# Rotating the query and key tiles with a TensorE product instead of row-swapping DMAs

## The diff under test

The four DMAs per tile go. TensorE multiplies the normalized tile t-2 with the constant matrix `rotate` (a permutation with signs) into a new PSUM tile `prt`, behind product t and the sums of t-1. VectorE multiplies `prt` by `sin`, whose table has no signs any more. In each turn VectorE now rotates tile t-2 before it evacuates tile t; it did so last before.

```diff
+        t2 = s.sb("nq_t2", [P, COLS])
...
+        prt = s.ps("nq_prt", [P, 2, 512])
-        swapped = s.sb("nq_swapped", [P, 2, COLS])
...
-            def swap_rows(t):
-                sp.wait_ge(normed, t + 1)
-                for q in range(4):
-                    src, dst = (slice(32 * v, 32 * (v + 1)) for v in (q, q ^ 1))
-                    sp.dma_start(swapped[dst, t % 2, :], n[src, t % 2, :]).then_inc(swap_landed[t % 2], 16)
...
                 w.load_piece(sp, t // 2, t % 2)
-                if 0 <= t - 5 < NR:
-                    swap_rows(t - 5)
...
                         mm.then_inc(summed, 1)
+                    if u in rotate:
+                        pe.wait_ge(normed, t - 1)
+                        for m, part in enumerate(HALF_PARTS):
+                            mm = pe.matmul(prt[:, m, 0:HALF], c["rotate"][:], n[:, u, part], start=True, stop=True)
+                        mm.then_inc(turned, 1)
...
-            def rotate_tile(t, u, i):
+            def rotate_tile(t, u):
                 dve.wait_ge(normed, t + 1)
                 dve.tensor_tensor(at(qk, t), n[:, u, :], c["cos"][:], ALU.mult).then_inc(times_cos, 1)
-                dve.wait_ge(swap_landed[u], 64 * i)
-                dve.tensor_tensor(swapped[:, u, :], swapped[:, u, :], c["sin"][:], ALU.mult).then_inc(times_sin, 1)
+                dve.wait_ge(turned, t + 1)
+                dve.tensor_tensor(halves(t2[:]), prt[:, :, 0:HALF], halves(c["sin"][:]), ALU.mult).then_inc(times_sin, 1)
                 dve.wait_ge(times_sin, t + 1)
-                dve.tensor_tensor(at(qk, t), at(qk, t), swapped[:, u, :], ALU.add).then_inc(rotated, 1)
+                dve.tensor_tensor(at(qk, t), at(qk, t), t2[:], ALU.add).then_inc(rotated, 1)
...
                     t = i * 2 + u
+                    if u in rotate:
+                        rotate_tile(t - 2, u)
                     evacuate(i, u, qk, t)
                     if u in norm:
                         norm_tile(t - 1, 1 - u)
-                    if u in rotate:
-                        rotate_tile(t - 2, u, i)
...
-        "cos": np.cos(ang).astype(f), "sin": (np.where(i % HD < HD // 2, -1, 1)[:, None] * np.sin(ang)).astype(f),
+        "cos": np.cos(ang).astype(f), "sin": np.sin(ang).astype(f),
```

More of the change, by code:

```diff
@@ L1323, in project_nsa @@
         pss = s.ps("nq_pss", [P, 2, 512])
-        swapped = s.sb("nq_swapped", [P, 2, COLS])
[L1325 to L1328, removed]
+        prt = s.ps("nq_prt", [P, 2, 512])
+        evacuated, stored, squared, summed, logged, scaled, normed, turned = (s.sem("nq_" + x) for x in (
+            "evacuated", "stored", "squared", "summed", "logged", "scaled", "normed", "turned"))
         times_cos, times_sin, rotated, tables_landed = (s.sem("nq_" + x) for x in (
@@ L1409, in _ @@
         def _(dve):
-            dve.memset(swapped[0:1, 0, 0:1], 0.0).then_inc(evacuated, 2)
+            dve.memset(t2[0:1, 0:1], 0.0).then_inc(evacuated, 2)
             dve.wait_ge(tables_landed, 16 * len(tables))
```

## The program it belongs to

```python
def rmsnorm(x, g):
    y = xf * lax.rsqrt(jnp.mean(xf * xf, axis=-1, keepdims=True) + EPS)
    return (y * g.astype(jnp.float32)).astype(x.dtype)

def rope(x, pos):
    ...
    x1, x2 = xf[..., :half], xf[..., half:]
    return jnp.concatenate([x1 * cos - x2 * sin, x2 * cos + x1 * sin], axis=-1).astype(x.dtype)

    q = rope(rmsnorm(q.reshape(b, length, NSA_HEADS, NSA_HEAD_DIM), w['nsa_q_norm']), pos)
    ...
    sk = rope(rmsnorm(sk, w['nsa_k_norm'][1]), pos)
    wk = rope(rmsnorm(wk, w['nsa_k_norm'][2]), pos)
```

## The kernel as it stood

| | |
|---|---|
| time, median of 3 runs | 1750.35 us (1740.93 to 1750.86) |
| the profiled execution's own time | 1740.93 us |
| its span | 1739.0 us |
| mean granted TensorE clock | 0.974 |
| PE busy | 1634.0 us (94%) |
| DVE, ACT, POOL busy | 962.3, 701.4, 682.9 us |
| the products of this stage (nq_pp) | 960 matmuls, first at 560.7 us, last at 686.6 us |
| summing matmuls of this stage (nq_pss) | 48, from 572.4 to 646.1 us |
| swapping DMAs of this stage | 48 issues, from 576.7 to 651.7 us |

### Profiler output for the unedited kernel

How to read it: one execution, slowest core, us unless ns; L and a number is a source line. 1 busy time by engine, 2 the same in 40 slices (tenths; PEclk the granted TensorE clock), 3 DMA queues, 4 the chain that set the end, 5 groups by cost and what they waited for, 6 DMA issues and landing times. The chain is left out here.

```text
span 1739.0 us, 33511 instructions
## 1 busy us (share of the span) xinstructions
PE 1634.0 (94%) x12964; PEld 1485.1 (85%) x12964; DVE 962.3 (55%) x1526; ACT 701.4 (40%) x1401; POOL 682.9 (39%) x376
## 2 busy tenths in 40 slices
PE   6999998887999999979998999999999999999999
PEld 5999996556899998546666899988799999999999
DVE  4577676997511463167773355533164688888200
ACT  4333336886511431245554324334323444444221
POOL 2334345985444333034444340012243444444443
PEclk9999998988999999979999999999999999999999
DMA  4222334552223554123003325445323222222233
GB/s 141 86 80 89 96 109 167 204 190 105 78 92 95 187 158 128 53 83 137 1 1 94 138 86 182 170 139 209 150 96 136 85 97 85 96 87 91 85 95 117
DMA packets 62845, 196.33 MB, mean 113 GB/s; under 512 B 7748, under 2 KB 20548, under 8 KB 59332
## 3 DMA queue, kind: packets, MB, share of 16 engines
q1 hardware_dynamic: 61444, 192.97, 33.2%
q10 hardware_dynamic: 1312, 2.14, 0.4%
HBM read 173.95 MB, written 22.14 MB: 113 GB/s over the span
## 5 line engine op out<-in xcount | busy, mean ns | idle before, releaser
L271 POOL TENSOR_TENSOR mm_ring<-mm_raw,mm_ring 128x1024 fp32r<-128x1024 f32 x153 | 376.1, 2459 | 689.7 <-ACT mm_ring L244 550.5
L244 ACT CAST mm_ring<-mm_raw 128x1024 fp32r<-128x1024 f32 x160 | 167.8, 1049 | 489.4 <-PE up_pp L283 229.1
L283 PE MATMUL up_pp<-h,mm_ring 128*128 128x260 f32 x2112 | 254.6, 283 | 2.6 <-DVE h L3087 2.0
L283 PEld LDWEIGHTS up_pp<-h,mm_ring 128*128 128x128 f32 x2112 | 254.0, 188 | 3.0 <-issue 3.0
L283 PE MATMUL ssd_pp<-h,ssd_ring 128*128 128x260 f32 x1872 | 227.6, 284 | 3.0 <-POOL ssd_ring L271 3.0
L283 PEld LDWEIGHTS ssd_pp<-h,ssd_ring 128*128 128x128 f32 x1872 | 227.0, 190 | 3.2 <-issue 3.2
L271 POOL TENSOR_TENSOR ssd_ring<-mixed,ssd_ring 128x1024 fp32r<-128x1024 f32 x41 | 99.4, 2425 | 166.3 <-ACT ssd_ring L244 150.4
L283 PE MATMUL up_pp<-act_t,mm_ring 128*128 128x260 f32 x1056 | 127.2, 282 | 2.6 <-POOL mm_ring L271 2.6
L283 PEld LDWEIGHTS up_pp<-act_t,mm_ring 128*128 128x128 f32 x1056 | 127.0, 188 | 2.8 <-issue 2.8
L283 PE MATMUL nq_pp<-h,mm_ring 128*128 128x260 f32 x960 | 119.9, 285 | 1.5 <-DVE nq_swapped L1410 1.5
L283 PEld LDWEIGHTS nq_pp<-h,mm_ring 128*128 128x128 f32 x960 | 117.1, 188 | 2.4 <-DVE nq_swapped L1410 1.7
(11 more groups left out here) (416 smaller groups left out, 2862.3 us busy)
## 6 DMA issues: line engine op xcount, KB each, us to landing
mm_raw<-in_w_up SPq DMA_DIRECT2D x44, 512.0 KB, 3.7
mixed<-in_w_ssd SPq DMA_DIRECT2D x41, 512.0 KB, 3.5
mem_ring<-in_mem_kv SPq DMA_DIRECT2D x16, 1024.0 KB, 5.7
mm_raw<-in_w_ssd_merge SPq DMA_DIRECT2D x24, 512.0 KB, 3.5
mm_raw<-in_w_mkv_qm SPq DMA_DIRECT2D x24, 512.0 KB, 3.6
mm_raw<-in_w_qk SPq DMA_DIRECT2D x20, 512.0 KB, 4.3
sc_seg<-cum_rows SPq DMA_DIRECT2D x16, 512.0 KB, 4.7
mixed<-in_ssd_state SPq DMA_DIRECT2D x16, 512.0 KB, 3.9
```

The source lines that it names most:

```text
L244: act.copy(self.ring[:, b % 2, 0], self.raw[:, b % 2]).then_inc(self.high, 1)
L271: pool.tensor_tensor(self.ring[:, u, 1], self.raw[:, u], self.ring[:, u, 0].bitcast(F32), ALU.subtract).then_inc(self.low, 1)
L283: last = pe.matmul(out(n), self.ring[:, b % 2, wn, k], x[:, xn, chunk + k, part], start=start and k == 0 and wn + xn == 0, stop=stop and k ...
```

## Expected

TensorE was taken as the bound, busy all 14.00 us of the stretch. 1750.35 us plus 6.4 us for the rotation gave 1756.8 us, put at 1756 us because one earlier run lay at 1740.93 us; range 1745 to 1762.

## Measured

The edit cost 0.64% of the run time.

The changed kernel takes 1757.45 us (median of 6 runs, 1754.87 to 1758.95) where the kernel before, run beside it, takes 1744.91 us (6 runs, 1740.93 to 1750.86). The two medians lie 12.5 us apart. The ratio, which goes by the means of the runs, is 1.0064 with a 95% interval of 1.0043 to 1.0086; on 1744.91 us that is 11.2 us more, between 7.5 and 15.0. The profiled execution took 1755.12 us, its span is 1753.0 us and the granted TensorE clock 0.972 on the mean.

The account below looks back on a forecast made before the run.

Parts of the forecast that it names:

- the removed DMAs: In this stage, VectorE waited for them once, for 0.5 us; removing them was counted as costing nothing on this path.
- VectorE's new order: In each turn of the stage, 2.1 us after the rotation's matmul; slot wanted some 6 us later, so nothing added.
- the rival by which the late evacuation would expose 2.1 us twelve times: Evacuation holds TensorE in each turn: 25 us more, 1782 us; strongest way to slower by over 1%, chance 0.05.
- the price of the matmuls: On TensorE in this stage, two fp32 matmuls per tile: 12 x 0.53 = 6.4 us added, all exposed.

## Afterwards

### Why the prediction was right, and where a term was too small

**What happened.** The change made the kernel 11.2 us slower (7.5 to 15.0) because it put two fp32 matmuls more per tile on TensorE, which was full in this stage: 10.4 us of it are seen there, the stage's products taking 136.3 instead of 125.9 us. With these matmuls alone added to the kernel before, the stage took the same 136.3 us; with them alone taken out of the changed kernel, it took 126.0 us and the kernel ran at 1.0003 (0.9990 to 1.0015) of the kernel before.

**Right: the removed DMAs were worth nothing.** The prediction read one wait of 0.5 us for the swapping DMAs in the whole stage and counted nothing for them. The changed kernel without its matmuls, which has lost the DMAs too, is no faster than the kernel before.

**Right: VectorE's new order costs nothing.** The evacuation now stands behind the rotation, and starts 4.2 us after the sums behind its product began instead of 0.3 us. The prediction held that its slot is wanted only a product later, and so it was: what VectorE has to do behind the rotation's matmuls took 2.9 us, not the 2.1 us forecast, as the addition took 1.59 us instead of 0.70, and ended 4.2 us before TensorE wanted the slot. With VectorE's old order put back in the changed kernel, the stage took 136.2 us. So the rival by which the late evacuation would expose 2.1 us twelve times, for 1782 us, did not come about.

**Mis-sized: the price of the matmuls.** The prediction took a turn, from the start of one product to the start of the next, of 6.65 us, subtracted the 6.12 us that the row of the product shows, and had 0.53 us for a pair of fp32 matmuls, 6.4 us in all. Measured, a pair costs 0.86 to 0.87 us and all twelve 10.4 us. The step that failed is the subtraction: 6.65 us is a distance between starts, but 6.12 us ends with the modelled end of the last matmul, which lies over the beginning of the next group. Where products follow each other with nothing between, in the last seven tiles of the stage in the kernel before, the last start comes 40.4 us after the first of 336, so a product takes 5.8 us, and 6.65 - 5.8 = 0.85 us was there to be read in the profile before. The starts inside a turn of the changed kernel say the same: the sums, a pair of the same kind, begin 0.87 us ahead of the rotation.

**What makes such a pair dear.** In the trace an fp32 matmul stands as two instructions, and the four of a pair are 0.87 / 4 = 0.22 us apart, where those of the product (fp32r, of the same 260 columns) are 0.121 us apart. With only the rotation's operands turned to fp32r, which makes one instruction of each matmul, a turn grew by 0.23 us instead of 0.86 us. The Trainium skill, "FP8 and Floating Point Precision", section "TensorE Precision Notes", says that true fp32 takes four passes through the array. By that rule, as an estimate that takes one cycle for each column of a pass, two matmuls of 260 columns at 2.4 GHz need 2 x 4 x 260 / 2400 = 0.867 us. The trace agrees: the pair took 0.87 us, 3.6 times the 2 x 0.121 us of two fp32r matmuls.

**The rest.** Beyond the 10.4 us, the profiled execution was some 3 us slower in the last two stages, 256.9 and 131.0 us against 255.4 and 129.6 us. This was the granted clock: behind two gaps of TensorE that are equally long in both kernels, 1.97 and 2.63 us, it fell to 0.73 and 0.57 in a stretch of 4 us in the kernel after and stayed at 1.00 in the kernel before, and each fall cost about 1.5 us. It does not go with the added matmuls. With VectorE's old order and the same work on TensorE the clock stayed at 1.00 there, and the stages took 255.5 and 129.6 us; with the rotation's matmuls taken out it fell behind both gaps, and they took 257.0 and 132.3 us. In the stage ahead of these two it was the kernel before that had the lower clock: its products took 47.6 us at 0.97 on the mean (1300 to 1350 us), those of the kernel after 46.1 us at 1.00 (1310 to 1360 us). Why it falls in one execution and not in another stays open.

**The total.** The forecast was 1756 us and 1757.45 us were measured, and that it came so close is luck: the increment was 6.4 us where 11.2 us were measured, 4.8 us too little, but it was added to a median of three runs, 1750.35 us, that lay 5.4 us above the 1744.91 us which six runs gave.

### What to carry to other kernels

Where TensorE is full, as it was in this stage, a data movement turned into a matmul is paid in full, and DMAs that nobody waits for give nothing back: ask first who waits for what is to be removed. Take the price of a matmul from the distance between starts on both sides of the subtraction, never from a start distance less a row's duration, whose end is modelled and overlaps the next group. An fp32 permutation costs 0.86 us per tile here and an fp32r one 0.23 us, so if a signed permutation must go to TensorE, its type is the first thing to settle, with what the rounding of the operand does to the result.

### What the runs showed of the hardware that was not expected

The change moved slowness from one VectorE operation to another. Timeline rows of VectorE and GpSimd (POOL) in the kernel after:

```profile
610.61 2.40 POOL L271 TENSOR_TENSOR mm_ring<-mm_raw,mm_ring 128x1024 fp32r<-128x1024 f32 x1 [5.07 <-ACT mm_ring L244]
...
618.17 2.39 POOL L271 TENSOR_TENSOR mm_ring<-mm_raw,mm_ring 128x1024 fp32r<-128x1024 f32 x1 [5.17 <-ACT mm_ring L244]
...
619.48 1.64 DVE L1424 TENSOR_TENSOR qk<-qk,nq_t 128x520 f32 x1
```

The addition, two operands in SBUF, took 0.70 us in the kernel before and takes 1.59 and 1.64 us here; the normalizing operation, whose two tile operands lie in SBUF as well, went the other way, from 1.60 us on the mean to 0.75 us in most turns. The slow one is each time the one that starts while GpSimd's subtraction runs, and it ends 0.55 to 0.56 us after that does: 611.97 + 1.59 = 613.56 against 610.61 + 2.40 = 613.01, and 621.12 against 620.56. The multiplication by the sine at 611.24, one operand in PSUM, took its 0.70 us inside the same subtraction. Which operation is the slow one follows this overlap and not VectorE's order: with the old order put back it is the normalizing one (1.50 to 1.73 us) in each turn, and with the new order but without the rotation's matmuls it is the normalizing one too (1.58 to 1.74 us), and it ends 0.55 to 0.57 us after the subtraction each time. It looks as if a VectorE operation with two SBUF operands that starts during GpSimd's is held until that ends; no run here isolates it. The Trainium skill, "VectorE: DVE Perf Modes", section "Two Vector instructions with no wait between them", speaks of a second SBUF read interface, shared with GpSimd, through which an operation with two SBUF inputs reads one of them, which is in line with these rows. Two operands may not be needed for it, though: in the kernel with the rotation as fp32r, the copy of the 128x128 matrix from SBUF to SBUF started at 565.97, during a subtraction from 565.95 to 568.29, took 2.40 us and ended 0.08 us after it. In the changed kernel the long additions cost nothing, since VectorE has 7.59 us of work in a stretch of 14.00 us; the long copy was what TensorE waited for ahead of the stage's first product.

The second surprise is how little idle time can stand ahead of a fall of the granted clock, and that it does not fall each time. In the kernel with the rotation as fp32r, 3.85 us without a matmul ahead of the stage's first product were followed by 0.67 and 0.90 in the next two stretches of 4 us, and the first two products took 1.5 us more. Behind the 1.4 to 1.5 us gap that the other kernels have there, it stayed at 1.00. But ahead of the last two stages the same gap of 1.97 us was followed by 1.00 in the kernel before and by 0.85 and 0.73 in the kernel after. So the length of a gap alone does not tell whether the clock falls, and one trace does not show that 3.85 us always bring it down. One such fall costs about 1.5 us here, which is more than the rotation of a tile (0.86 us), and a difference of 3 us between two single executions can be no more than two of them.
